# Moving the zero fill of the sorted rows from the first recurrent tiles to the sample tile

## Chip, cores and metric

The kernel runs on one core of one Trainium2 chip. The metric is the device time of one execution in microseconds (us), the median of several runs. Five engines run side by side, each with its own instruction stream, and meet only at semaphores: PE (TensorE, matrix products), DVE (VectorE), ACT (ScalarE), POOL (GpSimd) and SP (SyncE, which here only issues DMA transfers and waits).

## What is computed

One step of one decoder layer, for a prompt of 1024 tokens and 8 sampled sequences of 8 tokens each:

```
mix = W_out [ RWKV7_group(x) ; Retention_group(x) ]
x   = LayerNorm(alpha * x + mix)
x   = LayerNorm(alpha * x + HierMoE(x))     # top-1 expert group, then top-2 experts in it
x   = x + RMSNorm(sigmoid(x W_pg) * (p W_pp))
```

What matters here is the mixture of experts. Each token row goes to two of 16 experts. The kernel sorts the rows by expert into a table in DRAM, `sorted_h`, of 4096 rows by 1024 float32. Each expert's part of the table is padded to whole tiles of 128 rows, so some rows of the table are written by no token. The table is filled with zeros first, so that the expert stage, which reads whole tiles, reads no garbage there.

## The kernel before

The kernel runs in stages, each a block of code for all engines, with a barrier of all engines at its end:

- `project` (to about 325 us): the input projection in 9 row tiles, written to `proj` in DRAM.
- `mixer` (about 325 to 987 us): the two recurrent groups. `tiles` runs the prompt as 8 recurrent tiles of 128 tokens (t = 0 to 7), and then the sample tile (t = 8, `NT`) with its own epilogue `end` on each engine. A tile computes the front part of the next one on the way, and the output of tile t, `yT`, is turned and copied only during tile t + 1 (`turn_y`).
- `merge`, `route`, `experts`, `finish` (from 987 us on): output projection and first norm, the choice of experts and the scatter of the rows into `sorted_h`, the expert products, the last norms.

The order of the DMA transfers of `mixer` is written out by hand in SP's program. It loads tiles 0 and 1 (`load`, lines 679 to 682). Then, at lines 691 to 693, it waits for three memsets of POOL (`half_set`, one of them sets the tile `zero`, 128 x 256), and issues 32 transfers of 512 KB that write `zero`, read four times over, to all of `sorted_h`. Then a loop loads tile t + 2 and stores the `yT` of tile t (`store`, line 686). `load(t + 2)` waits for tile t to have released its buffers (line 669).

After the loop SP loads the sample tile and the two states (lines 701 and 702), stores the `yT` of tiles 6 and 7, and then, from line 707 on, stores the prompt's states `wkv_p` and `ret_p`, loads `w_out` in two halves into the buffer called `arena` (line 714; `merge` needs it first), stores the sample's states `ret_s` and `wkv_s` (lines 716 and 718) and the `yT` of the sample tile. Three waits end its program: for all stores of `yT`, for the five state stores, and, at line 722, for the zeros:

```
            sp.wait_ge(yT_out.sem, yT_out.at(NT))
            sp.wait_ge(st_out.sem, 16 * 5)
            sp.wait_ge(zeroed.sem, 16 * (SLOTS // P))
```

The block ends there, at a barrier of all engines (lines 1687 and 1690 in the trace). No engine starts `merge` before SP has passed these waits.

Besides SP, ACT issues DMA transfers in tiles 0 to 6: it fetches 512 KB pieces of the expert weights (line 1144), splits each into two half-precision parts with DVE (line 181 on ACT, 186 on DVE), and writes them to `ws` (line 1150).

Of the kernel before, what the change touches and what calls it, by code (L numbers as in the profile page):

```python
# [39 lines left out]
P = 128  # L40
# [41 lines left out]
SLOTS = (2 * (SEQ + TS) + NE * (P - 1)) // P * P  # L82
# [388 lines left out]
def mixer(nc, const, arena, proj, fconst, s0T_d, r0_d, yT_d, wkv_p, ret_p, wkv_s, ret_s, w_out, wo_in, wx, ws, sorted_h):  # L471

    signals = []
    with ExitStack() as ctx:
        def sb(name, shape):
            return ctx.enter_context(nc.sbuf_tensor("mx_" + name, shape, F32))
# [7 lines left out]
        def sig(name, per, by=1, primed=False):  # L484
            signals.append(Signal(nc, None, "mx_" + name, per, by, primed))
            return signals[-1]
# [61 lines left out]
        zero = sb("zero", [P, 256])  # L548
# [13 lines left out]
        half_set = sig("half_set", 1)  # L562
# [69 lines left out]
        zeroed = sig("zeroed", 1, 16)  # L632
# [25 lines left out]
        def later(t, n):  # L658

            return not isinstance(t, int) or t >= n  # L660


        @block.sync
        def _(sp):
            def load(t, u, k, sample=False):
                if later(t, 2):

                    sp.wait_ge(ya_d.sem, ya_d.at(t - 2, 4))
                    sp.nop(nofuse=True)

                sp.wait_ge(mix_d.sem, mix_d.at(t, 0))
                if sample:
                    rows = proj[SAMPLE0:SAMPLE0 + DB * (DS + 1)].rearrange("(b t) c -> b t c", b=DB)
                    sp.dma_start(sh[u][0:TS, :], rows[:, 1:, 0:SHIFT_W]).then_inc(rwkv_in[u].sem, 16)
                    sp.dma_start(past[0:TS, :], rows[:, :DS, IN_W:]).then_inc(rwkv_in[u].sem, 16)
                    sp.dma_start(curB[u][0:TS, :], rows[:, 1:, SHIFT_W:IN_W]).then_inc(ret_in[u].sem, 16)
                else:
                    own = proj[1:1 + SEQ].rearrange("(n p) c -> n p c", p=P)[t]
                    sp.dma_start(sh[u][:], own[:, 0:SHIFT_W]).then_inc(rwkv_in[u].sem, 16)
                    sp.dma_start(past[:], proj[0:SEQ].rearrange("(n p) c -> n p c", p=P)[t, :, IN_W:]).then_inc(rwkv_in[u].sem, 16)  # L680
                    sp.dma_start(curB[u][:], own[:, SHIFT_W:IN_W]).then_inc(ret_in[u].sem, 16)
                sp.dma_start(fc[u][:], fconst[t]).then_inc(ret_in[u].sem, 16)

            def store(t):
                sp.wait_ge(yT_a.sem, yT_a.at(t))
                sp.dma_start(yT_d[t], yT[:]).then_inc(yT_out.sem, 16)

            yT_out.prime(sp)
            load(0, 0, 0)
            load(1, 1, 0)  # L690
            sp.wait_ge(half_set.sem, 3)
            for j in range(SLOTS // P):
                sp.dma_start(sorted_h.rearrange("(j p) (b c) -> j p b c", p=P, b=4)[j], zero[:].unsqueeze(1).broadcast_to([P, 4, 256])).then_inc(zeroed.sem, 16)
            with sp.Fori(0, NT // 2 - 1) as i:
                for u in range(2):
                    load(2 * i + u + 2, u, i + 1)
                    store(2 * i + u)
            load(NT, 0, NT // 2, sample=True)
            for n in range(2):
                sp.wait_ge(pair_out[n].sem, 16 * ((TILE_CHUNKS * (NT - 1) - n + 1) // 2))  # L700
            sp.dma_start(s0T[:], s0T_d).then_inc(s0T_in.sem, 16)
            sp.dma_start(r0[:], r0_d).then_inc(s0T_in.sem, 16)
            store(NT - 2)
            store(NT - 1)

            sp.wait_ge(state_d.sem, state_d.at(NT - 1))
            sp.dma_start(wkv_p, S[:]).then_inc(st_out.sem, 16)
            for o in range(2):
                r = slice(64 * o, 64 * o + 64)
                sp.dma_start(ret_p[r], R[r, :, o]).then_inc(st_out.sem, 16)  # L710
            sp.wait_ge(ya_d.sem, ya_d.at(NT - 1))
            for half in range(2):
                cols = slice(512 * half, 512 * half + 512)
                sp.dma_start(arena.w_out()[:, :, cols], w_out[:, :, cols]).then_inc(wo_in[half].sem, 16)
            sp.wait_ge(rnew_d.sem, 4)
            sp.dma_start(ret_s, r0[:]).then_inc(st_out.sem, 16)
            sp.wait_ge(unew_d.sem, 4)
            sp.dma_start(wkv_s, s0T[:]).then_inc(st_out.sem, 16)
            store(NT)
# [3 lines that stand above are left out]
# [2029 lines left out]
```

## Time and profile before

| | us |
|---|---|
| median of 3 runs | 1655.24 (1654.49 to 1660.4) |
| profiled execution | 1659.6 |
| span of its trace, first to last instruction | 1657.9 |
| PE busy | 1416.1 (85% of the span) |
| DVE busy | 964.2 (58%) |
| DMA | 338.37 MB, mean 204 GB/s |

A busy share is a mean over stages with different limits, so each stage is read by itself. In the views below, "busy" is time in which an engine works; an instruction that waits shows the wait in square brackets with the engine or the transfer that ended it. SP has no busy time: its rows are DMA issues, and the time of such a row is that of issuing, not of the transfer. DMA shares and GB/s are of the core's 16 DMA engines together. KB are 1024 bytes, GB/s are 10^9 bytes per second.

### The profile page before, as it was taken

Reading aid. Unit: us, or ns where it says so; the run is one execution under the profiler, and the core shown is the slowest. Engines: PE = TensorE matmul, PEld = TensorE weight load, DVE = VectorE, ACT = ScalarE, POOL = GpSimd, SP = SyncE. Lnnn points to the kernel's source line nnn. Section 1 sums busy time; section 2 is a strip of 40 time slices with the busy share of each in tenths; the row PEclk is TensorE's granted clock in tenths of the full one; section 3 lists DMA queues with packets and bytes.
Section 4 is the critical chain, followed back from the end, with each engine's and each line's share of the span. In section 5 each row is a group of like instructions: output and inputs, shape, how many; then the busy total and the mean of one; then the engine's idle time right before and its main releaser. Section 6 shows DMA issues by size and latency. Waiting matters only on the chain. (4 is left out here: it accounts for less than half of the span.)

```text
span 1657.9 us, 25533 instructions
## 1 busy us (share of the span) xinstructions
PE 1416.1 (85%) x9026; PEld 933.1 (56%) x9027; DVE 964.2 (58%) x1534; ACT 488.8 (29%) x785; POOL 450.8 (27%) x439
## 2 busy tenths in 40 slices
PE   6999999778898888789888858992299999986897
PEld 3555566457787777678777724552155555533443
DVE  5465544268778597687968565444034343345775
ACT  3233334233333333334323113220033233232232
POOL 0122222132735347164462111111301000002321
PEclk9999999879999899999999759995599999997999
DMA  9899999896442324414330062325979899323431
GB/s 390 314 365 376 360 344 331 288 356 237 158 157 72 138 102 157 158 51 157 102 100 14 2 230 110 114 80 218 344 276 347 341 349 350 127 103 122 148 131 45
DMA packets 108911, 338.37 MB, mean 204 GB/s; under 512 B 9744, under 2 KB 43152, under 8 KB 106136
## 3 DMA queue, kind: packets, MB, share of 16 engines
q1 hardware_dynamic: 63000, 169.07, 27.6%
q0 software_dynamic: 31136, 114.57, 19.1%
q10 hardware_dynamic: 14688, 53.48, 8.9%
q8 instruction: 65, 1.06, 0.3%
q14 instruction: 22, 0.18, 0.0%
HBM read 204.18 MB, written 132.94 MB: 203 GB/s over the span
## 5 line engine op out<-in xcount | busy, mean ns | idle before, releaser
L303 PE MATMUL pj_ps<-pj_wh,pj_xh 128*128 128x448 f16 (+1 forms) x576 | 196.5, 341 | 14.3 <-DVE pj_wl L186 14.3
L303 PE MATMUL pj_ps<-pj_wl,pj_xh 128*128 128x448 f16 (+1 forms) x576 | 196.3, 341 | 0.0
L303 PE MATMUL pj_ps<-pj_wh,pj_xl 128*128 128x448 f16 (+1 forms) x576 | 196.3, 341 | 0.0
L1617 POOL TENSOR_TENSOR mx_ET<-mx_G,arena 128x512 f32<-128x512 f32 x80 | 132.8, 1683 | 132.2 <-ACT mx_G L1093 126.9
L2214 PE MATMUL ex_ps<-ex_w,ex_xh 128*128 x512 | 154.3, 383 | 2.6 <-issue 1.6
L186 DVE SCALAR_TENSOR_TENSOR pj_xT<-pj_xT 128x1024 f16<-128x1024 f32 x61 | 74.7, 1225 | 98.9 <-ACT pj_xT L181 98.8
L842 PE MATMUL mx_ps<-mx_M,mx_ET 128*128 128x128 f32 x672 | 89.5, 286 | 24.6 <-POOL mx_ET L1617 14.3
L181 ACT ACTIVATE pj_xT<-pj_xT 128x1024 f16<-128x1024 f32 x61 | 64.4, 1056 | 147.4 <-DMA pj_xT<-in_wx 136.7
L857 PE MATMUL mx_ps<-mx_X,mx_MT 128*128 128x128 f32 x656 | 91.6, 283 | 18.4 <-ACT mx_X L1103 18.4
L842 PEld LDWEIGHTS mx_ps<-mx_M,mx_ET 128*128 128x128 f32 x672 | 80.9, 196 | 38.3 <-POOL mx_ET L1617 30.6
L2534 PE MATMUL fi_gate<-h_rows,fi_hh 128*128 128x512 f16 x288 | 87.3, 385 | 14.0 <-DVE fi_hl L186 14.0
L2214 PE MATMUL ex_ps<-ex_w,ex_xl 128*128 x256 | 98.0, 383 | 0.0
L857 PEld LDWEIGHTS mx_ps<-mx_X,mx_MT 128*128 128x128 f32 x656 | 80.5, 193 | 28.2 <-ACT mx_X L1103 23.8
L2320 DVE SCALAR_TENSOR_TENSOR ex_th<-ex_th,ex_ps 128x256 f32<-128x256 f32 x32 | 13.5, 421 | 131.6 <-ACT ex_th L2278 131.6
L303 PEld LDWEIGHTS pj_ps<-pj_wh,pj_xh 128*128 128x128 f16 x576 | 56.6, 98 | 59.3 <-issue 14.8
L860 PE MATMUL mx_ps<-mx_MT,mx_X 128*128 128x128 f32 x672 | 88.9, 276 | 0.0
L1103 ACT COPY mx_X<-mx_ps 128x512 f32<-128x512 f32 x84 | 47.4, 583 | 127.7 <-PE mx_ps L842 126.4
L320 POOL DMA_DIRECT2D pj_xT<-in_wx x61 | 32.4, 532 | 186.5 <-DMA ws<-pj_xT 159.7
L2214 PEld LDWEIGHTS ex_ps<-ex_w,ex_xh 128*128 128x128 f16 x512 | 50.5, 99 | 57.8 <-issue 5.5
L303 PEld LDWEIGHTS pj_ps<-pj_wh,pj_xl 128*128 128x128 f16 x576 | 56.6, 98 | 45.5 <-issue 1.1
L303 PEld LDWEIGHTS pj_ps<-pj_wl,pj_xh 128*128 128x128 f16 x576 | 56.6, 98 | 45.4 <-issue 0.9
L860 PEld LDWEIGHTS mx_ps<-mx_MT,mx_X 128*128 128x128 f32 x672 | 82.0, 193 | 0.0
(429 smaller groups left out, 3034.8 us busy)
## 6 DMA issues: line engine op xcount, KB each, us to landing
ex_w<-ws SPq DMA_DIRECT2D x16, 2048.0 KB, 10.6
pj_xT<-in_wx POOLq DMA_DIRECT2D x61, 512.0 KB, 6.2
ws<-pj_xT POOLq DMA_DIRECT2D x61, 512.0 KB, 6.9
mx_s0T<-in_wx ACTq DMA_DIRECT2D x35, 512.0 KB, 4.7
ws<-mx_r ACTq DMA_DIRECT2D x35, 512.0 KB, 2.9
sorted_h<-mx_zero SPq DMA_DIRECT2D x32, 512.0 KB, 8.7
arena<-ws SPq DMA_DIRECT2D x16, 1024.0 KB, 14.1
ex_x<-sorted_h POOLq DMA_DIRECT2D x32, 512.0 KB, 7.8
```

Of the source, the lines that this page charges most:

```text
L181: return act.activation(hi, x, ACT.Copy, scale=scale)
L186: return dve.scalar_tensor_tensor(lo, x, scale, hi, ALU.mult, ALU.subtract)
L303: mm = nc.tensor.matmul(bank[b][:, 0:width], x[:, m, k], packed(y, u, mixed)[:, k], start=(k == 0 and n == 0), stop=(k == KD - 1 and n == 2))
L320: pool.dma_start(raw[c % ring], wx[c]).then_inc(raw_in[c % ring], 16)
L842: m = mm(B[2 + g][:, h * P:(h + 1) * P], ET[g][:, h], M[g][:, h], start=True, stop=True)
L857: m = mm(B[4 + g][:, h * P:(h + 1) * P], MT[g][:, h], X[g][:, h], start=True, stop=True)
L860: m = mm(B[6 + g][:, h * P:(h + 1) * P], X[g][:, h], MT[g][:, h], start=True, stop=True)
L1103: cp(X[g][:], B[2 + g][:].rearrange("p (h t) -> p h t", t=P)).then_inc(x_a.sem, 1)
L1617: tt(ET[g][:], G[:, g::2, 0], m, ALU.mult).then_inc(et_g.sem, 1)
L2214: m = mm(B[u][:], a[u][:, k], w, start=(k == 0 and n == 0), stop=(k == KD - 1 and n == 2))
L2320: nc.vector.scalar_tensor_tensor(th[u][:], th[u][:], 1.0, B[u][:, 0:FE], ALU.add, ALU.mult).then_inc(hid_d.sem, 1)
L2534: m = nc.tensor.matmul(bank[:], x[:, k], w[:, k, cols], start=(k == 0 and n == 0), stop=(k == blocks - 1 and n == 2))
```

## The change

The wait for the memsets and the loop that issues the 32 zero transfers are taken from behind `load(1, 1, 0)` and put behind `store(NT - 1)`, the store of tile 7's `yT`. Nothing else changes: the same 32 transfers, on the same queue, and the same wait for them at the end of the block.

```
             load(0, 0, 0)
             load(1, 1, 0)
-            sp.wait_ge(half_set.sem, 3)
-            for j in range(SLOTS // P):
-                sp.dma_start(sorted_h.rearrange("(j p) (b c) -> j p b c", p=P, b=4)[j], zero[:].unsqueeze(1).broadcast_to([P, 4, 256])).then_inc(zeroed.sem, 16)
             with sp.Fori(0, NT // 2 - 1) as i:
...
             store(NT - 2)
             store(NT - 1)
+            sp.wait_ge(half_set.sem, 3)
+            for j in range(SLOTS // P):
+                sp.dma_start(sorted_h.rearrange("(j p) (b c) -> j p b c", p=P, b=4)[j], zero[:].unsqueeze(1).broadcast_to([P, 4, 256])).then_inc(zeroed.sem, 16)

             sp.wait_ge(state_d.sem, state_d.at(NT - 1))
             sp.dma_start(wkv_p, S[:]).then_inc(st_out.sem, 16)
```

## Rows read from the trace of the kernel before

**Rows 1.** SP's DMA issues in order of time, 325 to 425 us: start, duration, what.

```profile
334.40 0.33 SPq L679 DMA_DIRECT2D arena<-proj  x1
335.72 0.64 SPq L682 DMA_DIRECT2D arena<-in_fconst  x1
336.41 52.62 SPq L693 DMA_DIRECT2D sorted_h<-mx_zero  x32
419.15 0.36 SPq L679 DMA_DIRECT2D mx_sh<-proj  x1
```

**Rows 2.** What SP waited for, 325 to 480 us: total us, times, longest.

```profile
SPq L669 <- DVE mx_t L1409: 29.6, 1, 29.6
```

**Rows 3.** Windows: length, busy of PE, PEld, DVE, ACT, POOL, clock, DMA share, GB/s.

```profile
346.00:374.00 28.00, 24.49 (x201) 21.75 (x202) 17.09 (x34) 9.02 (x15) 13.79 (x11) 0.88 1.08 386
350.50:417.00 66.50, 61.33 (x497) 54.31 (x496) 45.87 (x79) 23.40 (x41) 24.61 (x17) 0.95 0.80 285
484.00:550.00 66.00, 60.27 (x494) 53.21 (x494) 53.19 (x89) 24.30 (x44) 33.34 (x22) 0.97 0.35 127
```

**Rows 4.** What ACT waited for a transfer, in tile 0 (350.5 to 417 us).

```profile
ACT mx_r L181 <- DMA mx_s0T<-in_wx: 4.0, 1, 4.0
```

**Rows 5.** PE's instructions in order of time, the same step in tile 0 and tile 1.

```profile
390.33 1.16 PE L857 MATMUL mx_ps<-mx_X,mx_MT 128*128 128x128 f32 x8 [1.39 <-ACT mx_X L1103]
457.93 1.16 PE L857 MATMUL mx_ps<-mx_X,mx_MT 128*128 128x128 f32 x8 [1.21 <-ACT mx_X L1103]
```

**Rows 6.** All engines in order of time, 953 to 998 us, end of `mixer`, start of `merge`.

```profile
954.34 0.34 SPq L686 DMA_DIRECT2D yT_d<-mx_yT  x1
954.73 0.43 SPq L707 DMA_DIRECT2D out_wkv_p<-mx_S  x1
956.63 1.34 SPq L714 DMA_DIRECT2D arena<-in_w_out  x2
982.37 0.59 ACT L1194 COPY mx_yT<-mx_ps 128x512 f32<-128x512 f32 x1 [5.57 <-PE mx_ps L998]
982.98 0.33 SPq L686 DMA_DIRECT2D yT_d<-mx_yT  x1
986.99 0.34 SPq L1773 DMA_DIRECT2D mg_gb<-in_vec  x1
995.08 1.06 ACT L181 ACTIVATE mg_yh<-mg_yT 128x1024 f16<-128x1024 f32 x1 [6.00 <-DMA mg_yT<-yT_d]
```

**Rows 7.** What SP waited for at the end of `mixer`: total us, times, longest.

```profile
SPq L1687 <- DMA yT_d<-mx_yT: 2.2, 1, 2.2
```

**Rows 8.** DMA issues of 940 to 990 us: count, KB each, us to landing.

```profile
arena<-in_w_out SPq DMA_DIRECT2D x2, 2048.0 KB, 11.9
yT_d<-mx_yT SPq DMA_DIRECT2D x2, 512.0 KB, 2.6
out_ret_s<-mx_r SPq DMA_DIRECT2D x1, 1024.0 KB, 16.6
out_wkv_s<-mx_s0T SPq DMA_DIRECT2D x1, 1024.0 KB, 3.8
out_wkv_p<-mx_S SPq DMA_DIRECT2D x1, 128.0 KB, 2.6
out_ret_p<-mx_R SPq DMA_DIRECT2D x2, 64.0 KB, 2.3
```

**Rows 9.** Windows of the end of `mixer` and the start of `merge`, columns as in rows 3.

```profile
954.00:974.00 20.00, 18.65 (x80) 9.85 (x76) 16.84 (x30) 1.57 (x3) 3.19 (x2) 0.50 0.86 301
954.00:986.00 32.00, 20.86 (x88) 11.28 (x84) 23.69 (x40) 2.74 (x5) 3.43 (x2) 0.50 0.66 238
962.00:966.00 4.00, 4.00 (x14) 1.96 (x15) 2.48 (x5) 0.00 (x0) 0.00 (x0) 0.50 1.05 371
966.00:970.00 4.00, 4.00 (x12) 1.78 (x10) 3.90 (x8) 0.63 (x1) 0.00 (x0) 0.50 1.04 353
994.00:998.00 4.00, 0.55 (x2) 0.28 (x3) 1.83 (x2) 2.92 (x4) 0.00 (x0) 0.50 1.01 410
```

More of the change, by code:

```diff
@@ L690, in _ @@
             load(1, 1, 0)
-            sp.wait_ge(half_set.sem, 3)
-            for j in range(SLOTS // P):
-                sp.dma_start(sorted_h.rearrange("(j p) (b c) -> j p b c", p=P, b=4)[j], zero[:].unsqueeze(1).broadcast_to([P, 4, 256])).then_inc(zeroed.sem, 16)
             with sp.Fori(0, NT // 2 - 1) as i:
@@ L704, in _ @@
             store(NT - 1)
+            sp.wait_ge(half_set.sem, 3)
+            for j in range(SLOTS // P):
+                sp.dma_start(sorted_h.rearrange("(j p) (b c) -> j p b c", p=P, b=4)[j], zero[:].unsqueeze(1).broadcast_to([P, 4, 256])).then_inc(zeroed.sem, 16)
             sp.wait_ge(state_d.sem, state_d.at(NT - 1))
```

## The prediction

> **What bounds the kernel at the two places.** I read first where the moved instructions stand now, then where they will stand, and at each place asked which wait ends last.
>
> At the old place SP issues the 32 zeros in one row of 52.62 us, from 336.41 us on [rows 1]. A single issue of another transfer there takes 0.3 to 0.6 us, so these issues are held back by the transfers themselves: the queue is full. The reader is to see in the windows that the DMA engines are saturated meanwhile, at a share of 1.08 and 386 GB/s over 346 to 374 us, while PE is busy 24.49 of 28 us [rows 3]. So in tiles 0 and 1 the zeros run under a stage that PE bounds. In the whole of tile 0 PE is busy 61.33 of 66.5 us; tile 2, with no zeros, has 60.27 of 66.0 [rows 3]. PE idles 5.2 us in the one and 5.7 us in the other.
>
> At the new place I read SP's issues at the end of `mixer` [rows 6]. SP reaches the store of tile 7's `yT` at 954.34 us, since that `yT` is copied only during the sample tile. The computing of the sample tile ends with ACT's copy at 982.37 us, its store is issued at 982.98, and SP's last wait, 2.2 us, is for that store [rows 7]. SP's first issue of `merge` is at 986.99 us [rows 6]. So `mixer` ends by a chain of compute, and SP's transfers fit beside it: in 954 to 986 us the DMA engines move 238 GB/s x 32 us = 7.62 MB, at a share of 0.66 [rows 9]. The listed transfers [rows 8] say the same: 4096 KB of `w_out`, 1024 each of `ret_s` and `wkv_s`, 128 of `wkv_p`, 2 x 64 of `ret_p` and 2 x 512 of `yT` are 7424 KB = 7.60 MB.
>
> **The change, part by part.**
>
> *Taken from the first tiles.* Three things could be given back there. SP's time: 52.6 us of issuing, but then SP sits 29.6 us at line 669 for tile 0 to release its buffers [rows 2], and issues the next load at 419.15 us as it would anyway. Gain 0; it would cost only if the zeros were over 29.6 us longer. The load of tile 1: it is issued ahead of the zeros, at 334.40 to 335.72 us [rows 1], so it isn't behind them. The weight pieces that ACT fetches on its own queue share the DMA engines with the zeros, and once in tile 0 ACT waits 4.0 us for one [rows 4]. What of that reaches PE is seen at the next step that needs ACT: PE waits 1.39 us there in tile 0, and 1.21 us at the same step in tile 1 [rows 5]. So 0.2 us. The bound from above is all of PE's idle time in tile 0, 5.2 us; the bound from below is 0, since work on these engines is only taken away. I take 0.2, the row of the step itself.
>
> *Put into the sample tile.* The wait for the memsets has nothing left to wait for at 954 us: they run at the start of `mixer`. What is new is that SP is held while it issues the zeros. Behind them on SP are the stores of `wkv_p` and `ret_p`, the load of `w_out`, the stores of `ret_s`, `wkv_s` and the last `yT`, and then the wait for the zeros. All engines wait for SP at the barrier, and `merge` cannot begin. The zeros have no work left to hide under but 954 to 985 us.
>
> The bytes. Zeros: 32 x 512 KB = 16.78 MB. Tile 7's `yT`, just ahead of them: 0.52 MB. What comes behind them: 6912 KB = 7.08 MB [rows 8]. Together 24.38 MB, of which 7.60 MB are there already.
>
> The rates. The zeros moved almost alone in 346 to 374 us, at 386 GB/s with one 512 KB fetch among it [rows 3]; I take 385. For what comes behind, mostly the `w_out` load and `ret_s`, the two windows in which they run at a full queue show 371 and 353 GB/s [rows 9]; I take their mean, 362. The fixed part of a transfer: a `yT` store lands after 2.6 us [rows 8], and 0.52 MB at 385 GB/s are 1.36, so 1.2 us are left for its start and its end.
>
> The sum, on the trace's own time scale:
>
> 954.34 us (store of tile 7 issued) + 1.2 + 17.30 MB / 385 GB/s = 44.9 us, so the zeros are done at 1000.4. Then 7.08 MB / 362 GB/s = 19.6 us, and the last store lands at 1020.0. From the end of that wait to the first issue of `merge` it was 986.99 - (982.98 + 2.6) = 1.4 us; so `merge` begins at 1021.4 us in place of 986.99. That is **34.4 us later**. Less the 0.2 us from tile 0: 34.2 us.
>
> Everything that the compute engines do in the sample tile may be slowed by the full DMA queues, by up to some 35 us, and cost nothing, since SP is later still. ACT's copy into `yT` needs tile 7's store to be done; that goes ahead of the zeros. `w_out` lands before the last store, so `merge` finds it ready as now, and its first wait, 6.0 us for `yT` [rows 6], stays what it is. PE starts `merge` at a granted clock of 0.50 (1.2 of 2.4 GHz) now as after a longer idle time [rows 9], so I see no new cost there.
>
> The bounds of the unknown rates. Fastest: all 24.38 MB at 410 GB/s, the most that a window shows [rows 9], is 59.5 us, `merge` at 1016.4, 29.5 us later; with all 5.2 us gained in tile 0, 24 us. Slowest: the zeros as slowly as SP issued them while other transfers ran, 16.78 MB in 52.6 us = 319 GB/s [rows 1], and the rest at the mean of 954 to 974 us, 301 GB/s [rows 9]: 54.2 + 23.5 = 77.7 us, `merge` 47.7 us later. I stay at 34.2 us because the zeros' own rate was seen over 28 us, and they are 70% of the bytes.
>
> The Trainium skill (DMA: Bandwidth & Descriptors, Specifications) gives a limit of about 358 GB/s for a core's traffic with HBM. By it the 24.38 MB would take 68.1 us, an estimate, and `merge` would begin about 38 us later. The trace does not agree: the zeros, all of them writes to DRAM, ran above that for 28 us [rows 3].
>
> **The rivals.**
>
> *A slower mix.* Writes, then a mix of a load and stores, over a longer stretch than any now; the rate settles at the lower of the two windows with `w_out`, 353 GB/s [rows 9]: 69.1 us, `merge` 39 us later, 1694 us. Towards the slowest bound it is 1703. It speaks for it that the rates beside `w_out` vary; against it, the steady 386. The limit of the skill's page would come out here.
>
> *Tile 0 gives more back.* If ACT's 4.0 us and PE's other small waits all come from the crowded DMA engines, tile 0 is up to 5.2 us shorter and the loss is 29 us: 1684 us. Against it stands that PE idles no more in tile 0 than in tile 2.
>
> *Not slower: the zeros drain under the sample tile.* Place: 955.5 to 985.6 us, between the start of the queue and the landing of the last store. Then SP's last waits would return when they do now, and the time would be 1655, or 1650 with tile 0's share. It decides at 24.38 MB in 30.1 us, that is 810 GB/s; the trace shows 410 at most. Also the zeros would have to be issued before the store of tile 7, and SP's program is in order. It would have to be that the change does not do what it says.
>
> **How the numbers follow.** The profiled execution of before took 1659.6 us (span 1657.9); the same with the change would take 1659.6 + 34.2 = 1693.8. That execution lies 4.4 us above the median of the runs, 1655.24, so as a median I predict 1655.24 + 34.2 = 1689.4 us, 2.1% more.
>
> Chances: the forecast, 31 to 37 us more, 0.80; the slower mix, 37 to 48 us, 0.10; tile 0's gain, 24 to 31 us, 0.08; hidden zeros 0.02. The range takes in most of the first three, 26 to 45 us more: 1681 to 1700. A measurement of this kernel can tell some 0.5%, 8 us, from no change; all cases but the last are beyond it. Faster 0.01, within 0.5% 0.01, slower 0.98.
>
> **What would show it.** In the profile of the changed kernel: SP's row of line 693 begins at about 954.7 us and lasts 35 to 45 us; the DMA share is about 1.05 from 956 to 1020 us; the `w_out` issues come near 995 us in place of 956.63; SP's last wait ends near 1020 and `merge` starts near 1021.4, with PE, DVE, ACT and POOL idle from about 985 on. Tile 0 is as long as before within 1 us, with no wait of ACT for a weight piece. From `merge` on all is moved by the same time. I am wrong if tile 0 or 1 gets shorter by several us, if the rate of the zeros is not near 385 GB/s, or if something after `merge`'s start changes its own length.

## The result, and the profile after

The changed kernel takes 1691.2 us (median of 4 runs, 1689.95 to 1694.38); the kernel before took 1657.82 us beside it (4 runs, 1654.49 to 1663.15; the three runs that gave 1655.24 and one more). The ratio is 1.0205, with a 95% interval of 1.0182 to 1.0228: 33.4 us slower, where 34.2 us were forecast. The profiled execution took 1692.14 us, its span is 1690.4 us.

SP's issues after the change (start, duration, what) answer to [rows 1] and [rows 6]:

```profile
335.37 0.65 SPq L682 DMA_DIRECT2D arena<-in_fconst  x1
417.26 0.35 SPq L679 DMA_DIRECT2D mx_sh<-proj  x1
...
950.42 0.34 SPq L686 DMA_DIRECT2D yT_d<-mx_yT  x1
...
950.80 39.66 SPq L704 DMA_DIRECT2D sorted_h<-mx_zero  x32
990.50 1.27 SPq L707 DMA_DIRECT2D out_wkv_p<-mx_S  x1
...
993.08 2.27 SPq L714 DMA_DIRECT2D arena<-in_w_out  x2
...
1000.67 0.60 SPq L686 DMA_DIRECT2D yT_d<-mx_yT  x1
1016.22 0.35 SPq L1773 DMA_DIRECT2D mg_gb<-in_vec  x1
```

The reader is to see two distances. From the store of tile 7's `yT` to the first issue of `merge` it was 986.99 - 954.34 = 32.65 us before [rows 6]; now it is 1016.22 - 950.42 = 65.80 us, so **33.15 us more**. And the first tiles: the load at 417.26 us still comes when tile 0 releases its buffers, though SP has nothing to issue in between.

What the engines did meanwhile, in all engines' order of time:

```profile
978.15 0.58 ACT L1194 COPY mx_yT<-mx_ps 128x512 f32<-128x512 f32 x1 [5.57 <-PE mx_ps L998]
...
1016.30 2.00 ACT L181 ACTIVATE mg_woh<-arena 128x1024 f16<-128x1024 f32 x2 [37.57 <-PEq L1690]
...
1024.38 1.06 ACT L181 ACTIVATE mg_yh<-mg_yT 128x1024 f16<-128x1024 f32 x1 [6.08 <-DMA mg_yT<-yT_d]
```

The sample tile's computing is done at 978.7 us, and ACT then waits 37.57 us at the barrier. The first wait inside `merge` is 6.08 us, as it was 6.00 before [rows 6]. The windows (length, busy of PE, PEld, DVE, ACT, POOL, granted clock, DMA share, GB/s) show what it waits for:

```profile
956.00:996.00 40.00, 9.70 (x26) 2.98 (x24) 20.36 (x35) 1.80 (x3) 3.43 (x2) 0.51 1.09 385
996.00:1014.00 18.00, 0.00 (x0) 0.00 (x0) 0.00 (x0) 0.00 (x0) 0.00 (x0) 0.50 1.03 395
```

For 40 us the zeros move at 385 GB/s, while what is left of the sample tile's computing ends; for 18 us more the other transfers move at 395 GB/s and no engine has anything to do. SP's own waits say the same, in place of the 2.2 us of [rows 7]:

```profile
SPq L722 <- DMA out_wkv_s<-mx_s0T: 12.3, 1, 12.3
SPq L1687 <- DMA yT_d<-mx_yT: 1.2, 1, 1.2
```

The two first traces differ by 32.5 us in span. By place: the store of tile 7 comes 3.92 us earlier (954.34 to 950.42), the end of `mixer` is 33.15 us longer, and from the start of `merge` to the end it is 674.2 us in place of 670.9, 3.3 us longer. The first of these need not be the change's, and the third is not shown to be, as second traces of both kernels say below.

### The profile page after: what moved, and what is told of

It reads as the page before. It is cut to its first block and busy times, and to the rows that moved or that the text cites. A ratio compares the mean times of both kernels' runs of the same rounds, so it can differ in the third digit from the quotient of the medians.

```text
span 1690.4 us, 25533 instructions
## 1 busy us (share of the span) xinstructions
PE 1411.7 (84%) x9026; PEld 929.1 (55%) x9027; DVE 963.7 (57%) x1534; ACT 488.0 (29%) x785; POOL 451.4 (27%) x439
## 5 line engine op out<-in xcount | busy, mean ns | idle before, releaser
L1827 PE MATMUL mg_ps<-mg_woh,mg_yh 128*128 128x512 f16 x144 | 56.3, 391 | 48.6 <-DVE mg_yl L186 48.6
```

The source lines that it names most:

```text
L1827: m = nc.tensor.matmul(B[2 * u + half][:], x[u][:, k], w[:, k, 512 * half:512 * half + 512], start=(k == 0 and n == 0), stop=(k == KD - 1 ...
```

## The experiments

My theory was that bytes decide: the end of `mixer` has room for some zeros beside its own transfers, whatever does not fit is waited for at the end of the block, and the price is set by the rate of the DMA engines. Against it stood: a price per late zero from the first on; a price of any place behind the loop; a price of `w_out` queued behind the zeros. In the table, "end of mixer" is the distance from the issue of tile 7's store to the first issue of `merge` in the trace.

| kernel | zeros late | end of mixer, us | median, us | ratio to before (95%) |
|---|---|---|---|---|
| before | 0 | 32.65 | 1657.82 | |
| tile7 | 0 (all 32 under tile 7) | 32.35 | 1658.06 | 1.0001 (0.9986 to 1.0016) |
| late8 | 8 | 36.43 | 1660.92 | 1.0024 (1.0010 to 1.0039) |
| late16 | 16 | 46.66 | 1670.73 | 1.0086 (1.0052 to 1.0120) |
| late16_small | 16 | 45.34 | 1671.63 | 1.0074 (1.0048 to 1.0100) |
| after | 32 | 65.80 | 1691.2 | 1.0205 (1.0182 to 1.0228) |
| last | 32, at the very end | 76.03 | 1700.47 | 1.0261 (1.0229 to 1.0294) |
| in_merge | 32, in the next stage | 32.35 | 1663.19 | 1.0026 (1.0008 to 1.0044) |

Tile7, late8, late16 and last were timed beside runs of the kernel before with a median of 1657.49 us, late16_small and in_merge beside 1659.43 us.

**late8 and late16: part of the zeros late.** The first 24 or 16 stay at the old place. The diff is that of late8, against the kernel before; late16 has 16 for 8.

```
             load(1, 1, 0)
             sp.wait_ge(half_set.sem, 3)
-            for j in range(SLOTS // P):
+            for j in range(SLOTS // P - 8):
...
             store(NT - 1)
+            sp.wait_ge(half_set.sem, 3)
+            for j in range(SLOTS // P - 8, SLOTS // P):
...
```

> 24 zeros stay at the old place, the last 8 go behind tile 7's yT store. Theory (overflow): the end of the mixer has room for some zeros beside its own transfers, and only what doesn't fit costs. From tile 7's store: 1.2 us + (0.52 + 4.19 MB) / 385 GB/s = 12.2, then 5.5 MB at the 391 GB/s of the changed kernel 14.1, so SP is at 27.5 us, about when the sample tile's last states and yT are ready (28.6 us); the merge stage begins 33 us after tile 7's store in place of 32.7: 0 to 1.5 us more than before. Rival (proportion): every late zero costs the same, 8/32 of 33.4 us = 8.3 us more.

> 16 zeros stay at the old place, the last 16 go behind tile 7's yT store. Theory (overflow): 1.2 + (0.52 + 8.39 MB) / 385 GB/s = 23.1, + 7.08 MB / 391 GB/s = 18.1, + 1.4 to the start of merge = 43.8 us from tile 7's store in place of 32.7: 11 us more than before. Rival (proportion): half of 33.4 us, 16.7 us more.

Neither theory had the number. Late8 ends `mixer` 3.8 us later than before (forecast 0 to 1.5, rival 8.3), late16 14.0 us (forecast 11, rival 16.7); the timed ratios give 4.0 and 14.2 us. The shape is the theory's: 8 zeros cost 0.47 us each, the next 8 cost 1.28 each, the next 16 cost 1.20 each. One zero of 0.52 MB at 385 GB/s is 1.36 us, so the first few are indeed hidden and the rest pay about full price; with an equal price from the first zero on, the first 8 would have cost as much each as the last 16. The size was off, because I had taken the rate of the transfers behind the zeros, 391 GB/s, from the changed kernel. In late16 the zeros end, by the sum, at 948.67 + 1.2 + 23.1 = 973.0 us, and the rest at 995.33 - 1.4 = 993.9: 7.08 MB in 20.9 us, 339 GB/s. The same sum for late8 gives 7.08 MB from 961.7 to 983.3 us, 328 GB/s. The windows of late16 show the place (length, busy of PE, clock, DMA share, GB/s):

```profile
970.00:972.00 2.00, 0.14 (x1) 0.50 1.09 386
972.00:974.00 2.00, 0.00 (x0) 0.50 1.11 310
974.00:976.00 2.00, 0.76 (x4) 0.50 0.89 255
976.00:978.00 2.00, 0.36 (x2) 0.50 1.01 341
978.00:980.00 2.00, 0.00 (x0) 0.50 1.05 402
```

For some 6 us, where the three small stores and the start of `w_out` stand, the DMA engines are taken but move less.

**late16_small: the small stores moved away from that place.** The diff is against late16.

```
-            sp.wait_ge(state_d.sem, state_d.at(NT - 1))
-            sp.dma_start(wkv_p, S[:]).then_inc(st_out.sem, 16)
-            for o in range(2):
-                r = slice(64 * o, 64 * o + 64)
-                sp.dma_start(ret_p[r], R[r, :, o]).then_inc(st_out.sem, 16)
...
             sp.dma_start(ret_s, r0[:]).then_inc(st_out.sem, 16)
+            sp.wait_ge(state_d.sem, state_d.at(NT - 1))
+            sp.dma_start(wkv_p, S[:]).then_inc(st_out.sem, 16)
+            for o in range(2):
+                r = slice(64 * o, 64 * o + 64)
+                sp.dma_start(ret_p[r], R[r, :, o]).then_inc(st_out.sem, 16)
```

> Late16 with one more edit: the three small stores wkv_p and ret_p go behind ret_s, so that the load of w_out comes right behind the 16 late zeros. In late16, merge began 46.7 us after tile 7's store, and the DMA engines fell to 255 to 310 GB/s for some 4 us where the small stores and the start of w_out stood. Theory (SP runs only some 5 us ahead of the queue, and spends 3 us of it on the small stores, so that w_out is queued too late): w_out is issued 3 us earlier, no fall, merge 43.5 to 45 us after tile 7's store. Rival (loads of w_out are slower by themselves, or the small transfers cost the queue their time wherever they stand): 46 to 47 us.

45.34 us, 1.3 us less than late16: between the two, nearer to the theory. `w_out` is issued at 973.78 us, in time, but its start still shows a fall, and the small stores show one where they now stand:

```profile
976.00:978.00 2.00, 0.00 (x0) 0.50 1.09 386
978.00:980.00 2.00, 0.00 (x0) 0.50 1.09 341
980.00:982.00 2.00, 0.98 (x4) 0.50 0.93 285
982.00:984.00 2.00, 0.14 (x1) 0.50 1.04 402
984.00:986.00 2.00, 0.00 (x0) 0.50 1.05 393
986.00:988.00 2.00, 0.00 (x0) 0.50 1.02 332
```

This fits a fall of which part comes from SP queueing `w_out` too late and part stays wherever these transfers stand. It does not show it: in the new place the small stores stand beside another transfer, and each variant has one trace. Why the rate falls for some 4 us where stores change to a load was not tried; it stays open. In timed runs the two variants can't be told apart.

**tile7: all zeros under another tile that PE bounds.** Here too they are gone from the first tiles.

```
             sp.dma_start(r0[:], r0_d).then_inc(s0T_in.sem, 16)
+            sp.wait_ge(half_set.sem, 3)
+            for j in range(SLOTS // P):
...
             store(NT - 2)
```

> All 32 zeros go behind the loads of the two states, ahead of tile 6's yT store: they run under tile 7, where ACT fetches no weight pieces and the DMA engines are idle. Theory: SP issues from about 837 to 888 us and is free before tile 6's yT is ready (891.8), PE bounds the tile, so the time is that of the kernel before, -0.3 to +1 us. Rival (any place after the loop costs, because the loads and stores of the mixer's end need the queue, or because crowded DMA engines slow a tile): several us more than before.

The ratio is 1.0001. SP's row of zeros and the window over it:

```profile
836.52 53.33 SPq L702 DMA_DIRECT2D sorted_h<-mx_zero  x32
```

```profile
837.00:889.00 52.00, 47.37 (x370) 41.62 (x366) 35.35 (x66) 11.87 (x25) 27.85 (x20) 0.93 1.05 351
```

The DMA engines are nearly as full as they were in tile 0 (a share of 1.05, and 1.08 there [rows 3]), and PE goes on. SP is free at 889.9 us, ahead of tile 6's `yT` store at 892.59. A place behind the loop costs nothing that these runs can tell from 0 (2.7 us at most, by the interval) if compute covers it and the store behind it is not yet due.

**last: all zeros behind everything else.** They are gone from the first tiles too.

```
             store(NT)
+            sp.wait_ge(half_set.sem, 3)
+            for j in range(SLOTS // P):
...
             sp.wait_ge(yT_out.sem, yT_out.at(NT))
```

> All 32 zeros go to the very end of SP's program, behind the store of the sample tile's yT, so that w_out and all the states go as in the kernel before. Theory (bytes against the wait at the end of the block): nothing is left to hide them; 982.98 + 1.2 + 17.30 MB / 385 GB/s = 44.9, + 1.4 gives merge at 1030.5, 43.5 us more than before, 10 us worse than the change. Rival (the price is w_out queued behind the zeros): about as before, 0 to 5 us more.

The end of `mixer` is 76.03 us, 43.4 more than before; timed 43 us more. Here `w_out` is loaded as in the kernel before, and the kernel is slower than the changed one: the price is not `w_out` behind the zeros. It also measures what the change still hides, 76.03 - 65.80 = 10.2 us.

```profile
980.49 39.19 SPq L719 DMA_DIRECT2D sorted_h<-mx_zero  x32
1027.81 0.35 SPq L1773 DMA_DIRECT2D mg_gb<-in_vec  x1
```

```profile
981.50:1024.00 42.50, 0.00 (x0) 0.00 (x0) 0.00 (x0) 0.00 (x0) 0.00 (x0) 0.50 1.08 385
```

This window is the zeros' time by itself: 42.5 us at 385 GB/s with no other engine at work.

**in_merge: later still, but with compute over it.** The lines are of SP's program in `merge`; SP's loop and its wait for the zeros are gone from `mixer`, and the tile `zero` is `merge`'s own, set by POOL there.

```
             sp.dma_start(shift_s, last).then_inc(stored.sem, 16)
+            sp.wait_ge(half_set.sem, 2)
+            for j in range(SLOTS // P):
...
             sp.wait_ge(stored.sem, 16 * (TILES + 2))
+            sp.wait_ge(zeroed.sem, 16 * (SLOTS // P))
```

> All 32 zeros are issued by SP in merge, behind its constants, from a zero tile of merge's own, and waited for at the end of merge. Theory (what costs is that the end of the mixer waits for the zeros with nothing to compute): the mixer ends as in the kernel before; merge is bound by PE and DVE and its loads of 1 MB in about 13 us per tile get half of the DMA engines, so 0 to 5 us more than before. Rival (zeros cost their 43 us anywhere behind tile 7): 30 us or more.

1.0026, 4.3 us more than before. `mixer` ends as ever (32.35 us), and `merge` takes 1137.21 - 983.44 = 153.8 us in place of 1136.78 - 986.99 = 149.8. The window of the zeros shows PE at work under them:

```profile
986.00:1030.00 44.00, 34.35 (x161) 16.53 (x162) 22.35 (x29) 11.79 (x13) 5.51 (x7) 0.86 1.04 377
```

What ACT waits for the loads of `yT` in the whole of `merge` (before, then in_merge) has grown by 5.2 us, so the loads beside the zeros are later. That the 4 us come from this alone is not shown:

```profile
ACT mg_yh L181 <- DMA mg_yT<-yT_d: 15.8, 8, 6.0
ACT mg_yh L181 <- DMA mg_yT<-yT_d: 21.0, 7, 6.4
```

So 32 zeros behind tile 7 cost 4 us where work goes on, and 33 or 43 us where all engines wait for them.

**before_again and after_again: both kernels profiled a second time.**

> The kernel before, looked at once more. In its first trace tile 7's yT store came 62.5 us after tile 6's, with a granted clock of 0.64 in 940 to 955 us; in the changed kernel it came 57.8 us after, at 1.00. Reading 1 (the clock differs from one execution to the next, whatever the place of the zeros): the distance may come out anywhere in 57 to 63 us, following the clock in that window. Reading 2 (zeros in the first tiles lower the clock there): again 62 us and about 0.64.

> The changed kernel, looked at once more. From tile 7's store to the start of merge 65.8 us as in its first trace, within 0.5 us, since it is set by bytes. The distance of the stores of tile 6 and 7: reading 1 anywhere in 57 to 63 us, reading 2 about 58 us.

The two executions took 1661.7 us (before) and 1695.99 us (changed). The distances of the stores of tiles 6 and 7 are 62.5 us (before) and 62.6 us (changed; 57.8 in its first trace) in the second traces, at a granted clock of 0.70 and 0.67 in 940 to 955 us. The first row is of the changed kernel's first trace, the second of its second, the third of the second trace of the kernel before:

```profile
940.00:955.00 15.00, 13.55 (x143) 10.05 (x143) 14.66 (x23) 3.37 (x6) 2.98 (x2) 1.00 0.27 98
```

```profile
940.00:955.00 15.00, 13.64 (x93) 0.67 0.01 2
```

```profile
940.00:955.00 15.00, 13.64 (x97) 0.70 0.01 2
```

The same kernel has PE at its full 2.4 GHz there in one execution and falls to 1.2 GHz in the middle of the window in another. So the second reading fails, and the 3.92 us that the first trace seemed to gain ahead of the store need not come from the zeros. Late16 and late16_small, whose programs are the same up to that store, differ alike: 57.8 and 62.5 us. The end of `mixer` in the changed kernel's second trace is 66.03 us, 33.4 more than the 32.65 of the kernel before, which is the same in both its traces:

```profile
955.76 0.34 SPq L686 DMA_DIRECT2D yT_d<-mx_yT  x1
1021.79 0.35 SPq L1773 DMA_DIRECT2D mg_gb<-in_vec  x1
```

The time from the start of `merge` to the end is 674.2 and 672.5 us in the two traces of the changed kernel, and 669.3 to 671.3 us in the seven others of kernels that do not touch it. Whether the change has a part in these 1 to 5 us is not shown; the medians, 33.4 us apart (30.2 to 37.8 by the interval), are accounted for by the end of `mixer` alone.

## Why the prediction was right

**What bounds the end of `mixer`**: right. SP was expected to be held from 954.7 us for 35 to 45 us (950.80, 39.66 us), `w_out` near 995 us (993.08), all compute idle from about 985 us (978.7), and the full queue to near 1020 us. In the second trace, with tile 7's store 1.4 us from where it was in the forecast, `merge` begins at 1021.79 us; forecast was 1021.4, with the store 1.4 us earlier and the distance 1.0 us longer. The prediction allowed for a slower sample tile under the full queues; it is not slower: from tile 7's store to the start of ACT's last copy it is 982.37 - 954.34 = 28.0 us before and 978.15 - 950.42 = 27.7 us now.

**The zeros' term**, 17.30 MB at 385 GB/s = 44.9 us: right. The window of 40 us shows 385. The Trainium skill (DMA: Bandwidth & Descriptors, Specifications) has about 358 GB/s as the limit of a core with HBM, a stack's 716 GB/s divided by two cores; the trace of this kernel, which runs on one core, does not agree, at 385 for 40 us and 395 for the 18 us after them. That rival, and the slower mix, fall with it.

**The transfers behind them**, 7.08 MB at 362 GB/s = 19.6 us: too long. From the end of the zeros by the sum, 950.42 + 46.1 = 996.5 us, to the last landing, 1016.22 - 1.4 = 1014.8, they took 18.3 us, 387 GB/s; in the second trace 18.5 us. So the term was 1.1 to 1.3 us too large, which is the difference of the distances (67.1 us forecast from tile 7's store, 65.80 and 66.03 measured). The two rows that I averaged [rows 9] stand 5 to 13 us behind the first issue of `w_out`. They hold a slow stretch, and the fast end of the same load lay outside them, in windows of 2 us of the kernel before:

```profile
966.00:968.00 2.00, 2.00 (x6) 0.50 1.03 321
970.00:972.00 2.00, 2.00 (x7) 0.50 1.04 430
```

The same transfers ran at 328 GB/s in late8, 339 in late16 and 387 here, so that 362 came within 7% was in part luck. Late8 and late16 show the opposite error: there the 391 GB/s was too fast.

**What tile 0 gives back**, 0.2 us: too small at the step that it was read from, and harmless. ACT's 4.0 us wait [rows 4] is gone in both traces of the changed kernel, and PE's wait at the step of [rows 5] is now 1.39 - 0.53 = 0.9 us shorter. At the same step of tile 1 it is 1.21 us as before, so tile 1 was no measure of what the zeros cost:

```profile
389.85 1.16 PE L857 MATMUL mx_ps<-mx_X,mx_MT 128*128 128x128 f32 x8 [0.53 <-ACT mx_X L1103]
457.38 1.16 PE L857 MATMUL mx_ps<-mx_X,mx_MT 128*128 128x128 f32 x8 [1.21 <-ACT mx_X L1103]
```

Tile 0 was to be as long as before within 1 us. From the last load of tile 1 to the first load of tile 2, which waits for tile 0, it is 417.26 - 335.37 = 81.89 us in place of 419.15 - 335.72 = 83.43, 1.5 us less, and some 1 us less in the second traces. How much of it is kept is not shown: at tile 0's `yT` store the first traces differ by 0.2 us and the second by 1.1, and late8, with 24 zeros left in place, is ahead of all four (139.1 us behind that load of tile 1, where they have 140.5 to 141.6). The bound of 5.2 us was far off; tile7, which takes the zeros from tile 0 too, is no faster in the runs than before.

**The hidden case** asked for 810 GB/s. The highest rate of a 2 us window in the end of the changed `mixer` is 438:

```profile
1010.00:1012.00 2.00, 0.00 (x0) 0.50 1.04 438
```

It was rightly left at 2 in 100, and last shows how much the end of the changed `mixer` does hide, 10.2 us.

## What to carry to other kernels

A transfer that nobody reads for hundreds of microseconds is free, or nearly so, only under work that another engine bounds; put just ahead of a barrier that waits for it, it costs its bytes over the rate of the DMA engines, less the queue's idle time there. Read the DMA share of the stage that a transfer is moved into, and add up the bytes that must land before the barrier, those queued behind it too. When two traces are compared, take the distance between two events that enclose the change, and take two traces of each kernel before a clock that differs elsewhere is put down to it.

## What the hardware showed that was not expected

SP is held by a full queue: it issued 32 transfers of 512 KB in 39.66 us with little else for the DMA engines to move, and in 52.62 us with ACT's transfers beside them [rows 1]. It left them some 5 to 7 us before the last had landed: in late16 at 968.3 us, with the zeros done at 973.0 by the sum, and in last it waits

```profile
SPq L722 <- DMA sorted_h<-mx_zero: 6.6, 1, 6.6
```

after the last issue. Small transfers that follow are issued inside these few microseconds. Where a load starts behind a run of stores the rate falls from 386 to 321 GB/s (changed kernel), 285 (late16_small) or 255 (late16), for one to three windows of 2 us, with the DMA engines still taken, at a share of 0.89 to 1.11; in late8 it falls to 195 at a share of 0.80. Loads and stores of larger pieces then reach 416 to 442 GB/s over 2 us, above the steady 385 of the zeros, whose source is read in pieces of 1 KB; whether the size of the pieces sets that rate was not tried.
